# Sublayer boundaries by token tile in a float32 decoder stack on one core

## The chip, the cores and the metric

One core of a Trainium2 chip runs the whole program once. The metric is the device time of one execution in microseconds (us); the kernel before has a median of 2297.3 us over three runs (2290.16 to 2299.35).

## The reference, cut to what matters

256 tokens of width 1024 go through two layers of four sublayers each, and through a second block of two. Every sublayer reads a normed copy of x and adds its (normed) result:

```
for l in range(2):
    x = x + 0.5 * rms(swiglu(rms(x), gate, up, down))            # ffn1, d_ff 2816
    x = x +       rms(parallel_head_groups(rms(x), ...) @ w_out) # "mixer"
    x = x +       rms(memory_cross_attention(rms(x), rms(mem)))  # attention
    x = x + 0.5 * rms(swiglu(rms(x), gate, up, down))            # ffn2
# second block: x = x + mixer2(rms(x)); x = x + swiglu(rms(x), ...); out = rms(x)
```

All is float32. A norm needs the whole row of a token, so it can't begin before the last weight of the sublayer has been used, and the next sublayer can't begin before the norm; but tokens don't depend on each other here.

## The kernel before, in words

**Products.** The 256 tokens are two tiles of 128. Each product of float32 numbers is three matmuls of the rounded format float32r: both operands are split into a high part (rounded) and a low part (the rest), and `mm3` (L1489) issues high x high, high x low, low x high. Weights come in 297 *units* of 128 x 2048 floats (1 MB). There are two kinds on PE:

- a *projection unit* (`proj_T`, L1501): two outputs of 128 columns, eight depth tiles, three matmuls each: 48 matmuls, each with an own 128 x 128 weight load and 256 moving columns (both token tiles at once);
- a *row unit* (`proj_rows`, L1529): two depth tiles of a down or output projection; here the tokens are the stationary side, one token tile at a time, and the weights move 512 columns wide: 24 matmuls into banks 0 to 3 (two token tiles, two halves of the 1024 outputs).

**The weight ring.** SP loads unit n into `raw` (L304), ACT copies it to the rounded `whi` (`split`, L330), POOL subtracts the low part into `wlo` in four pieces (L318), PE waits for that (`unit`, L1495). The ring has three buffers of each. A load waits until POOL has finished the unit three back, a rounding copy until PE has finished the unit three back. Each engine works strictly in the order in which its program is written, so ACT's copies stand between its other tasks. In the feed-forward, chunks run in hardware loops (`Prog.loop`), and so do SP's and POOL's unit loops.

**A boundary between sublayers.** The last row unit signals `first_rows` when token tile 0 is complete and `unit_done` when tile 1 is. Then, tile by tile: ACT squares the two halves of the row sum from the banks with an accumulator and takes the root (`postnorm`, L379); DVE multiplies by the norm's weights, takes the reciprocal and adds into x (L876); ACT squares x and takes the root (`prenorm`, L364); DVE scales x into `ub` (L860, the instruction is L866); PE transposes `ub` in 16 blocks into banks 4 to 7 (`transposes`, L1545; an instruction is L1554), ordered so that a bank is complete only when both token tiles are in it; ACT copies the high parts to `uT` (`hi_parts`, L372) and DVE subtracts the low parts (`lo_parts`, L868). PE's first projection unit waits bank by bank for these. There are nine such boundaries, one of them (before the last feed-forward) without the post-norm, and a start without rows.

**The stages.** A feed-forward is 11 chunks of a gate unit, an up unit and a row unit, with the row unit one chunk late: 33 units. Between the gate and the up unit of chunk 1 in ffn1, the memory is normed and transposed (`memory_norm`, L448, L941). After the mixer's first six projections a convolution and the two recurrences follow, mostly on DVE.

## Time and profile before

| | |
|---|---|
| median of the runs | 2297.3 us |
| the profiled execution: its own time, its span | 2297.4 us, 2295.6 us |
| mean granted TensorE clock | 0.956 |
| busy: PE, weight loads, POOL, ACT, DVE | 2114.9, 1998.7, 1558.6, 1019.7, 873.6 us |
| DMA | 332 MB, mean 145 GB/s |

PE is the matmul side of TensorE, PEld its weight loads. A line number is that of the kernel file, and since `mm3` records every projection matmul, L1491 to L1493 stand for all of them. "idle before" a group is the time in which its engine stood still just ahead of it, with what ended that. A matmul's own length (0.28 us) is longer than the step from one start to the next (0.12 us), since matmuls overlap in the array; steps between starts tell what PE can do. In the windows, the granted clock is a mean: 1.00 is 2.4 GHz, and 0.5 would be 1.2 GHz throughout.

### The profile page before, as it was taken

What the parts mean: (1) busy time and instruction counts of PE and PEld (TensorE: products, weight loads), DVE (VectorE), ACT (ScalarE), POOL (GpSimd) and SP (SyncE); (2) the same over time, 40 slices, a digit from 0 to 9 for tenths busy, and PEclk for the clock granted to TensorE, in tenths of its full rate; (3) what the DMA queues carried; (4) which work ended last, traced back from release to release, by engine and by line L of the source; (5) the groups of instructions that cost most, each with busy time, mean ns of one, the idle gap of its engine ahead of it and who ended that gap; (6) DMA issues with size and microseconds to landing.
All of it is one profiled execution on the core that took longest, in us unless ns stands there. A gap on an engine that the chain in (4) does not pass through costs nothing.

```text
span 2295.6 us, 37553 instructions
## 1 busy us (share of the span) xinstructions
PE 2114.9 (92%) x15066; PEld 1998.7 (87%) x15066; DVE 873.6 (38%) x1451; ACT 1019.7 (44%) x1177; POOL 1558.6 (68%) x1192
## 2 busy tenths in 40 slices
PE   6998978988899989989799888999889999999998
PEld 6998978887699979979788876999878899998997
DVE  4112866553310040027765533110477765113101
ACT  5435454225434363344542154443545565534433
POOL 5987763306488869877643064889646667787896
PEclk9999989989899999999899898999999999999999
DMA  6555432204255545554321032455423334444552
GB/s 268 184 184 177 153 110 93 74 19 142 100 180 183 183 177 185 189 176 165 111 92 63 30 130 109 175 191 182 176 95 126 124 126 150 147 176 160 188 183 110
DMA packets 48341, 332.17 MB, mean 145 GB/s; under 512 B 5344, under 2 KB 6240, under 8 KB 9824
## 3 DMA queue, kind: packets, MB, share of 16 engines
q1 hardware_dynamic: 43760, 314.66, 38.2%
q10 hardware_dynamic: 4464, 15.80, 2.0%
q8 instruction: 91, 1.49, 0.3%
q14 instruction: 26, 0.21, 0.0%
HBM read 329.40 MB, written 1.05 MB: 144 GB/s over the span
## 4 chain that ended last, share of the span: by engine, by line
POOL 54%; issue 36%; PE 9%; POOLq 1%; DVE 0%; DVEq 0%; ACT 0%; ACTq 0%
POOL wlo L318 54%; PE bank L1491 3%; PE bank L1492 3%; PE bank L1493 3%; DVE arena L866 0%; POOLq L132 0%; POOLq L315 0%; POOLq L137 0%; DVE x L1471 0%; POOLq L318 0%; DVEq L865 0%; DVEq L1470 0%; ACT arena L328 0%; PE bank L1554 0%; DVE uT_lo L873 0%
## 5 line engine op out<-in xcount | busy, mean ns | idle before, releaser
L318 POOL TENSOR_TENSOR wlo<-raw,whi 128x512 fp32r<-128x512 f32 x1188 | 1558.4, 1348 | 718.8 <-ACT whi L328 718.1
L1491 PE MATMUL bank<-uT_hi,whi 128*128 128x256 f32 x2784 | 797.6, 286 | 5.8 <-POOL wlo L318 4.1
L1492 PE MATMUL bank<-uT_lo,whi 128*128 128x256 f32 x2784 | 792.3, 285 | 0.0
L1493 PE MATMUL bank<-uT_hi,wlo 128*128 128x256 f32 x2784 | 791.8, 284 | 0.0
L328 ACT ACTIVATE whi<-raw 128x2048 fp32r<-128x2048 f32 x297 | 566.4, 1908 | 199.0 <-PE bank L1493 196.8
L1491 PEld LDWEIGHTS bank<-uT_hi,whi 128*128 128x128 f32 x2784 | 539.1, 194 | 12.7 <-issue 7.7
L1492 PEld LDWEIGHTS bank<-uT_lo,whi 128*128 128x128 f32 x2784 | 538.9, 194 | 2.8 <-issue 1.0
L1493 PEld LDWEIGHTS bank<-uT_hi,wlo 128*128 128x128 f32 x2784 | 538.6, 193 | 0.0
L328 ACT ACTIVATE arena<-bank 128x512 f32<-128x512 f32 (+1 forms) x305 | 178.0, 590 | 569.1 <-PE bank L1493 434.7
L895 DVE TENSOR_TENSOR arena<-arena,bank 128x512 f32<-128x512 f32 x55 | 37.9, 689 | 742.0 <-PE bank L1493 742.0
L1491 PE MATMUL bank<-whi,uT_hi 128*128 128x256 f32 (+1 forms) x576 | 188.6, 327 | 24.2 <-DVE arena L973 13.3
L1492 PE MATMUL bank<-wlo,uT_hi 128*128 128x256 f32 (+1 forms) x576 | 184.9, 321 | 0.0
L1493 PE MATMUL bank<-whi,uT_lo 128*128 128x256 f32 (+1 forms) x576 | 184.3, 320 | 0.0
L1491 PE MATMUL bank<-whi,hT_hi 128*128 128x512 f32 x440 | 171.8, 390 | 0.0
L1492 PE MATMUL bank<-wlo,hT_hi 128*128 128x512 f32 x440 | 171.8, 390 | 0.0
L1493 PE MATMUL bank<-whi,hT_lo 128*128 128x512 f32 x440 | 171.2, 389 | 0.0
L1491 PEld LDWEIGHTS bank<-whi,uT_hi 128*128 128x128 f32 x576 | 115.3, 200 | 34.0 <-DVE arena L973 15.0
L328 ACT ACTIVATE hT_hi<-arena 128x512 fp32r<-128x512 f32 x55 | 34.8, 633 | 226.7 <-DVE arena L895 226.7
L1492 PEld LDWEIGHTS bank<-wlo,uT_hi 128*128 128x128 f32 x576 | 115.3, 200 | 6.3
L1493 PEld LDWEIGHTS bank<-whi,uT_lo 128*128 128x128 f32 x576 | 115.0, 200 | 6.4
L1554 PE MATMUL bank<-cst,arena 128*128 128x128 f32 x256 | 51.2, 379 | 75.2 <-DVE arena L866 72.8
L1554 PEld LDWEIGHTS bank<-cst,arena 128*128 128x128 f32 x256 | 44.1, 199 | 81.9 <-DVE arena L866 66.3
(253 smaller groups left out, 2627.1 us busy)
## 6 DMA issues: line engine op xcount, KB each, us to landing
raw<-in_w SPq DMA_DIRECT2D x297, 1024.0 KB, 4.8
rows<-in_rows ACTq DMA_DIRECT2D x23, 512.0 KB, 4.8
arena<-in_mem ACTq DMA_DIRECT2D x2, 1024.0 KB, 6.7
x<-in_x SPq DMA_DIRECT2D x1, 1024.0 KB, 7.1
out<-x SPq DMA_DIRECT2D x1, 1024.0 KB, 4.0
arena<-in_amask ACTq DMA_DIRECT2D x1, 768.0 KB, 8.7
cst<-in_cst SPq DMA_DIRECT2D x1, 452.0 KB, 13.4
arena<-in_lvl SPq DMA_DIRECT2D x1, 448.0 KB, 12.7
```

Source lines behind the costliest of these rows:

```text
L318: r = pool.tensor_tensor(wlo[s][:, k], raw[s][:, k], whi[s][:, k].bitcast(F32), ALU.subtract)
L328: return act.activation(o, i, f, **k)
L895: tt(hb[q], sg[q], bank[5 + 2 * q][:, :], ALU.mult).then_inc(sems["ff_product"], 1)
L1491: pe.matmul(o, l[0], r[0], start=start, stop=False)
L1492: pe.matmul(o, l[0], r[1], start=False, stop=False)
L1493: return pe.matmul(o, l[1], r[0], start=False, stop=stop)
L1554: r = pe.transpose(bank[b][:, k * SEQ + t * P:k * SEQ + (t + 1) * P], src[:, t, f:f + P], ident)
```

## The change

At every boundary the last two row units are run by token tile: both units for tile 0, then both for tile 1, with a signal per half (`last_rows`). ACT and DVE follow an order written out by hand (`boundary`), by halves of 512 columns and per tile; the post-norm's weights are multiplied in place in the banks. Each token tile gets its own transposes, high and low parts (banks 4, 5 for tile 0, 6, 7 for tile 1), and the first two projection units of the next stage are run by token tile as well (`first_pair`): first tile 0 in eight phases, the transposes of tile 1 among them, then tile 1. A phase is one 128 x 128 output block of the pair; the high phases issue the two matmuls that need only the high part of the tokens, the low phases the third.

Weights: `whi` gets a fourth buffer, `raw` a fifth, and `wlo` is written over `raw` in place. A load now waits until PE has finished the unit five back, a rounding copy until PE has finished the unit four back. All hardware loops are written out. The memory's norm is taken after chunk 1 and its transposes go into chunks 3 and 4. At the start, half of x and the first unit are loaded first; at the end, each token tile is stored on its own. In the second mixer the first convolution banks are 0, 1, 6 and the small projection uses bank 4.

```diff
+RING = 4
+LAND = 5
...
-raw = [sb(f"raw{i}", [P, UNIT]) for i in range(RING)]
 whi = [sb(f"whi{i}", [P, UNIT], F32R) for i in range(RING)]
-wlo = [sb(f"wlo{i}", [P, UNIT], F32R) for i in range(RING)]
+land0 = nc.sbuf_base
+sb("landing", [P, LAND * UNIT])
+raw = [nc.alloc_sbuf_tensor_at(f"raw{i}", [P, UNIT], F32, offset=land0 + 4 * UNIT * i) for i in range(LAND)]
+wlo = [nc.alloc_sbuf_tensor_at(f"wlo{i}", [P, UNIT], F32R, offset=land0 + 4 * UNIT * i) for i in range(LAND)]
...
+    sp.dma_start(x[:, 0, :], a["x"][:, 0, :]).then_inc(sems["x_in0"], 16)
+    sp.dma_start(raw[0][:], a["w"][0]).then_inc(sems["raw_landed0"], 16)
     sp.dma_start(cst[:, 0:P], a["cst"][:, 0:P]).then_inc(sems["ident_in"], 16)
-    sp.dma_start(x[:], a["x"]).then_inc(sems["x_in"], 16)
...
+    sp.dma_start(x[:, 1, :], a["x"][:, 1, :]).then_inc(sems["x_in1"], 16)
...
+    for n in range(3, N_UNITS):
+        if n >= LAND:
+            sp.wait_ge(sems["unit_done"], n - LAND + 1)
+        sp.dma_start(raw[n % LAND][:], a["w"][n]).then_inc(sems[f"raw_landed{n % LAND}"], 16)
+    for t in range(NT):
+        sp.wait_ge(sems["out_ready"], t + 1)
+        sp.dma_start(out[0, t * P:(t + 1) * P, :], x[:, t, :]).then_inc(sems["stored"], 16)
+    sp.wait_ge(sems["stored"], 16 * NT)
...
+    for n in range(N_UNITS):
+        pool.wait_ge(sems["w_hi"], p.count("w_hi"))
+        for c in range(0, UNIT, UNIT // 4):
+            k = slice(c, c + UNIT // 4)
+            r = pool.tensor_tensor(wlo[n % LAND][:, k], raw[n % LAND][:, k], whi[n % RING][:, k].bitcast(F32),
+                                   ALU.subtract)
+        r.then_inc(sems["w_lo"], 1)
...
-            s = n % RING
-            act.wait_ge(sems[f"raw_landed{s}"], p.count(f"raw_landed{s}", 16))
+            s, b = n % RING, n % LAND
+            act.wait_ge(sems[f"raw_landed{b}"], p.count(f"raw_landed{b}", 16))
             if n >= RING:
                 act.wait_ge(sems["unit_done"], p.value("unit_done", n - RING + 1))
-            fn(whi[s][:], raw[s][:], AF.Copy).then_inc(sems["w_hi"], 1)
+            fn(whi[s][:], raw[b][:], AF.Copy).then_inc(sems["w_hi"], 1)
...
+    def sum_root(t, c0, n, eps, ready, done, source):
+        for h in range(2):
+            ready(h)
+            r = fn(junk[:, h * 512:(h + 1) * 512], source(h), AF.Square,
+                   accum_out=st[:, c0 + 2 * h + t:c0 + 2 * h + t + 1])
+            if done == "rms_post":
+                r.then_inc(sems["squared"], 1)
+            act.drain()
+            if h == 0:
+                fn(st[:, c0 + 4 + t:c0 + 5 + t], st[:, c0 + t:c0 + t + 1], AF.Identity, scale=1.0 / n, bias=eps)
+        fn(st[:, c0 + 6 + t:c0 + 7 + t], st[:, c0 + 2 + t:c0 + 3 + t], AF.Sqrt, scale=1.0 / n,
+           bias=st[:, c0 + 4 + t:c0 + 5 + t]).then_inc(sems[done], 1)
...
+    def post_root(t, half, last):
+        def rows_ready(h):
+            if 2 * t + h < 3:
+                act.wait_ge(sems["rows_done"], p.count("rows_done"))
+            else:
+                act.wait_ge(sems["unit_done"], last + 1)
+        sum_root(t, 40, D * half * half, st[:, 60:61] if half == 1.0 else st[:, 61:62],
+                 rows_ready, "rms_post", lambda h: bank[2 * t + h][:, :])
...
+    def pre_root(t):
+        def x_ready(h):
+            b = 2 * t + h
+            act.wait_ge(sems[f"x_part{b}"], p.count(f"x_part{b}"))
+        sum_root(t, 48, D, st[:, 60:61], x_ready, "rms_pre", lambda h: x[:, t, h * 512:(h + 1) * 512])
...
+    def u_hi(t):
+        for h in range(2):
+            b = 4 + 2 * t + h
+            act.wait_ge(sems[f"act_bank{b}"], p.count(f"act_bank{b}"))
+            fn(uT[0][:, 4 * h:4 * h + 4, t * P:(t + 1) * P], bank[b][:, :].rearrange("p (a b) -> p a b", a=4), AF.Copy)\
+                .then_inc(sems["u_hi"], 1)
+    def boundary(half, last):
+        if half:
+            post_root(0, half, last)
+        pre_root(0)
+        if half:
+            post_root(1, half, last)
+        u_hi(0)
+        pre_root(1)
+        split()
+        u_hi(1)
+        split()
     def hi_parts(dst, banks):
...
+    def pre_scale(t, w):
+        r = st[:, 54 + t:55 + t]
+        dve.wait_ge(sems["rms_pre"], p.count("rms_pre"))
+        dve.reciprocal(r, r)
+        dve.drain()
+        for h in range(2):
+            c = slice(h * 512, (h + 1) * 512)
+            stt(ub[:, t, c], x[:, t, c], r, w[:, c], ALU.mult, ALU.mult).then_inc(sems["u_ready"], 1)
...
+    def post_weigh(t, w):
+        for h in range(2):
+            dve.wait_ge(sems["squared"], p.count("squared"))
+            b = bank[2 * t + h][:, :]
+            tt(b, b, w[:, h * 512:(h + 1) * 512], ALU.mult)
...
+    def post_add(t, h):
+        c = slice(h * 512, (h + 1) * 512)
+        stt(x[:, t, c], bank[2 * t + h][:, :], st[:, 46 + t:47 + t], x[:, t, c], ALU.mult, ALU.add)\
+            .then_inc(sems[f"x_part{2 * t + h}"], 1)
...
+    def boundary():
+        w_post, w_pre = use_row(), use_row()
+        post_weigh(0, w_post)
+        post_recip(0)
+        post_add(0, 0)
+        post_add(0, 1)
+        pre_scale(0, w_pre)
+        post_weigh(1, w_post)
+        u_lo(0, 0)
+        post_recip(1)
+        post_add(1, 0)
+        u_lo(0, 1)
+        post_add(1, 1)
+        pre_scale(1, w_pre)
+        u_lo(1, 0)
+        u_lo(1, 1)
+        p.skip("rows_done", 3)
...
+    def half_rows(w, src, k0, t, h, first=False, last=False):
+        for k in range(2):
+            c = slice(k * D + h * 512, k * D + (h + 1) * 512)
+            tk = slice(t * P, (t + 1) * P)
+            r = mm3(bank[2 * t + h][:, :], (src[0][:, k0 + k, tk], src[1][:, k0 + k, tk]),
+                    (w[0][:, c], w[1][:, c]), first and k == 0, last and k == 1)
+        return r
...
+    def last_rows(src, k0, ready):
+        w = [unit()]
+        for t in range(NT):
+            for j in range(2):
+                if t == 0:
+                    ready[j]()
+                    if j:
+                        w.append(unit())
+                for h in range(2):
+                    r = half_rows(w[j], src, k0[j], t, h, False, j == 1)
+                    if j == 1 and (t, h) != (1, 1):
+                        r.then_inc(sems["rows_done"], 1)
+                if t == 1 and j == 0:
+                    r.then_inc(sems["unit_done"], 1)
+        r.then_inc(sems["unit_done"], 1)
+    def u_transposes(t):
+        for h in range(2):
+            b = 4 + 2 * t + h
+            pe.wait_ge(sems["u_ready"], p.count("u_ready"))
+            acquire(b, "dve")
+            for k in range(4):
+                f = (4 * h + k) * P
+                r = pe.transpose(bank[b][:, k * P:(k + 1) * P], ub[:, t, f:f + P], ident)
+            r.then_inc(sems[f"act_bank{b}"], 1)
+    def hi_phase(w, b, t, j, arriving=False):
+        o = bank[b][:, j * SEQ + t * P:j * SEQ + (t + 1) * P]
+        for k in range(KT):
+            if arriving and k % 4 == 0:
+                pe.wait_ge(sems["u_hi"], p.count("u_hi"))
+            c = slice(k * 256 + j * P, k * 256 + (j + 1) * P)
+            r = uT[0][:, k, t * P:(t + 1) * P]
+            pe.matmul(o, w[0][:, c], r, start=k == 0, stop=False)
+            pe.matmul(o, w[1][:, c], r, start=False, stop=False)
+    def lo_phase(w, b, t, j, arriving=False):
+        o = bank[b][:, j * SEQ + t * P:j * SEQ + (t + 1) * P]
+        for k in range(KT):
+            if arriving and k % 4 == 0:
+                n = 4 + 2 * t + k // 4
+                pe.wait_ge(sems[f"dve_read{n}"], p.count(f"dve_read{n}"))
+                del last_reader[n]
+            c = slice(k * 256 + j * P, k * 256 + (j + 1) * P)
+            r = pe.matmul(o, w[0][:, c], uT[1][:, k, t * P:(t + 1) * P], start=False, stop=k == KT - 1)
+        return r
+    def first_pair(banks, readers):
+        a, b = banks
+        u_transposes(0)
+        wa = unit()
+        acquire(a, readers[0])
+        hi_phase(wa, a, 0, 0, True)
+        wb = unit()
+        acquire(b, readers[1])
+        hi_phase(wb, b, 0, 0)
+        lo_phase(wa, a, 0, 0, True)
+        hi_phase(wa, a, 0, 1)
+        lo_phase(wa, a, 0, 1)
+        lo_phase(wb, b, 0, 0)
+        hi_phase(wb, b, 0, 1)
+        u_transposes(1)
+        lo_phase(wb, b, 0, 1)
+        hi_phase(wa, a, 1, 0, True)
+        hi_phase(wb, b, 1, 0)
+        lo_phase(wa, a, 1, 0, True)
+        hi_phase(wa, a, 1, 1)
+        lo_phase(wa, a, 1, 1).then_inc(sems["unit_done"], 1)
+        lo_phase(wb, b, 1, 0)
+        hi_phase(wb, b, 1, 1)
+        lo_phase(wb, b, 1, 1).then_inc(sems["unit_done"], 1)
...
+    def ffn(memory=False):
+        n = state["ffn"]
+        state["ffn"] += 1
+        def h_ready():
             pe.wait_ge(sems["h_lo"], p.count("h_lo"))
...
+        first_pair((0, 1), (None, None))
+        for c in range(1, CH):
+            q = c % 2
+            mem = memory and c in (3, 4)
+            proj_T(4 + 2 * q, None, uT, wait=memory and c in (4, 5))
+            if mem:
+                pe.wait_ge(sems["ff_product"], n * CH + c)
+                memory_transposes(c - 3, (4, 6)[c - 3])
+            proj_T(5 + 2 * q, None, uT, wait=memory and c in (4, 5))
+            if c < CH - 1:
+                h_ready()
+                if c == 1:
+                    for b in (0, 1):
+                        last_reader.pop(b, None)
+                proj_rows(hT, 2 - 2 * q, c == 1)
+        q = (CH - 1) % 2
+        last_rows(hT, (2 - 2 * q, 2 * q), (h_ready, h_ready))
```

The other call sites follow: `boundary(...)` takes the place of `postnorm`, `prenorm` and `hi_parts`/`lo_parts` on ACT and DVE, and `last_rows` and `first_pair` that of the last two `proj_rows`, the transposes and the first two `proj_T` on PE. Ahead of the second block ACT issues three small loads (L674 to L676); they stood after the post-norm's work on ACT and now stand before it.

## Rows read from the trace of the kernel before

**Rows 1.** The page, busy time and share of the span by engine.

```profile
PE 2114.9 (92%) x15066; PEld 1998.7 (87%) x15066; DVE 873.6 (38%) x1451; ACT 1019.7 (44%) x1177; POOL 1558.6 (68%) x1192
```

**Rows 2.** The page, the chain that ended last: shares of the span by engine.

```profile
POOL 54%; issue 36%; PE 9%; POOLq 1%; DVE 0%; DVEq 0%; ACT 0%; ACTq 0%
```

**Rows 3.** One window (length, engines' busy us, PEclk): layer 0's second feed-forward.

```profile
630.00:816.70 186.70, 186.70 (x1320) 176.01 (x1320) 20.77 (x29) 77.52 (x65) 160.13 (x128) 1.00 0.51 181
```

**Rows 4.** Windows, sum: nine boundaries, rows' end to second projection unit's end.

```profile
sum 196.60, PE 140.35 PEld 134.84 DVE 89.95 ACT 101.20 POOL 114.00; mean PE 15.59 PEld 14.98 DVE 9.99 ACT 11.24 POOL 12.67
```

**Rows 5.** Windows: the same, to the first projection matmul; first and sum.

```profile
215.00:226.00 11.00, 3.82 (x17) 3.30 (x17) 9.08 (x13) 6.09 (x16) 5.97 (x4) 0.72 0.53 191
sum 90.90, PE 34.68 PEld 29.14 DVE 73.70 ACT 60.70 POOL 52.32; mean PE 3.85 PEld 3.24 DVE 8.19 ACT 6.74 POOL 5.81
```

**Rows 6.** Who waited for whom: us in total, times, longest.

```profile
PE bank L1554 <- DVE arena L866: 72.8, 15, 11.7
PE bank L1491 <- POOL wlo L318: 12.2, 6, 3.4
```

**Rows 7.** PE weight loads by form (shape, count, busy us, mean ns).

```profile
L1491 PEld LDWEIGHTS bank<-uT_hi,hT_hi 128*16 128x16 f32 x16 | 1.5, 94 | 0.3
L1491 PEld LDWEIGHTS bank<-uT_hi,hT_hi 128*32 128x32 f32 x8 | 0.9, 108 | 0.0
L1491 PEld LDWEIGHTS bank<-uT_hi,whi 128*128 128x128 f32 x2784 | 539.1, 194 | 12.7 <-issue 7.7 <-DVE uT_lo L873 2.1 <-POOL wlo L318 1.0
```

**Rows 8.** PE in order of time (start, length): steps of 256, of 512.

```profile
230.00 0.28 PE L1491 MATMUL bank<-uT_hi,whi 128*128 128x256 f32 x1
...
237.44 0.28 PE L1493 MATMUL bank<-uT_hi,wlo 128*128 128x256 f32 x1
...
209.77 0.39 PE L1492 MATMUL bank<-wlo,hT_hi 128*128 128x512 f32 x1
...
214.76 0.39 PE L1493 MATMUL bank<-whi,hT_lo 128*128 128x512 f32 x1
```

**Rows 9.** PE in order of time: 64-column matmuls; transposes at full clock.

```profile
395.88 1.06 PE L1766 MATMUL bank<-arena 128*128 128x64 f32 x8
396.77 1.06 PE L1760 MATMUL bank<-arena 128*128 128x64 f32 x8
...
2007.77 1.97 PE L1554 MATMUL bank<-cst,arena 128*128 128x128 f32 x16 [0.93 <-ACT arena L328]
```

**Rows 10.** ACT and DVE in order of time: layer 0, mixer to attention.

```profile
541.16 0.60 ACT L328 ACTIVATE arena<-bank 128x512 f32<-128x512 f32 x1 [0.71 <-PE bank L1493]
542.51 0.66 ACT L328 ACTIVATE st<-st 128x1 f32<-128x1 f32 x2
544.27 0.30 ACT L328 ACTIVATE st<-st 128x1 f32<-128x1 f32 x1
...
544.27 1.28 DVE L887 SCALAR_TENSOR_TENSOR x<-arena,st,x 128x1024 f32<-128x1024 f32 x1
...
549.48 1.57 ACT L328 ACTIVATE uT_hi<-bank 128x512 fp32r<-128x512 f32 x3 [2.37 <-PE bank L1554]
```

**Rows 11.** PE in order of time: around the memory transposes of layer 1.

```profile
844.89 0.28 PE L1493 MATMUL bank<-uT_hi,wlo 128*128 128x256 f32 x1
...
851.43 0.36 PE L1491 MATMUL bank<-uT_hi,whi 128*128 128x256 f32 x1
```

**Rows 12.** PE and POOL in order of time: the start.

```profile
18.29 0.36 PE L1491 MATMUL bank<-uT_hi,whi 128*128 128x256 f32 x1 [3.00 <-POOL wlo L318]
...
62.38 0.39 PE L1491 MATMUL bank<-uT_hi,whi 128*128 128x256 f32 x1 [0.81 <-POOL wlo L318]
...
13.18 14.97 POOL L318 TENSOR_TENSOR wlo<-raw,whi 128x512 fp32r<-128x512 f32 x12 [12.73 <-ACT whi L328]
```

**Rows 13.** PE in order of time: a wait in layer 0's mixer.

```profile
305.42 0.55 PE L1491 MATMUL bank<-whi,uT_hi 128*128 128x256 f32 x1 [3.33 <-POOL wlo L318]
```

**Rows 14.** DVE in order of time: the end.

```profile
2286.77 1.29 DVE L1460 TENSOR_TENSOR x<-bank,x 128x512 f32<-128x512 f32 x2 [1.43 <-PE bank L1493]
```

More of the change, by code:

```diff
@@ L606, in _ @@
                 root_table()
-                split_to(last)
-                postnorm(last, 1.0)
-                prenorm(x, "x_ready")
-                hi_parts(uT, (4, 5, 6, 7))
+                boundary(1.0, last)
                 row()
@@ new lines, in post_recip, with row_add @@
+            def post_recip(t):
+                r = st[:, 46 + t:47 + t]
+                dve.wait_ge(sems["rms_post"], p.count("rms_post"))
+                dve.reciprocal(r, r)
+                dve.drain()
+            def post_add(t, h):
+                c = slice(h * 512, (h + 1) * 512)
+                stt(x[:, t, c], bank[2 * t + h][:, :], st[:, 46 + t:47 + t], x[:, t, c], ALU.mult, ALU.add)\
+                    .then_inc(sems[f"x_part{2 * t + h}"], 1)
+            def row_add(t, h, last):
+                c = slice(h * 512, (h + 1) * 512)
+                if 2 * t + h < 3:
+                    dve.wait_ge(sems["rows_done"], p.count("rows_done"))
+                else:
+                    dve.wait_ge(sems["unit_done"], last + 1)
+                tt(x[:, t, c], bank[2 * t + h][:, :], x[:, t, c], ALU.add).then_inc(sems[f"x_part{2 * t + h}"], 1)
@@ L899, in chunk @@
                        hT[0][:, 2 * q:2 * q + 2, :].bitcast(F32), ALU.subtract).then_inc(sems["h_lo"], 1)
-                chunk(0, u0)
-                if between:
-                    between()
-                chunk(1, u0 + 2)
-                chunk(2, u0 + 5)
-                with p.loop((CH - 3) // 2, {"unit_done": 6, "silu_gate": 2, "h_hi": 2}):
-                    chunk(3, u0 + 8)
-                    chunk(4, u0 + 11)
-                return u0 + 32
+                    if memory and c == 1:
+                        memory_scale()
+                    if c == 4 and tables:
+                        tables()
             dve.memset(st[:, 60:61], EPS)
@@ L1534, in proj_rows @@
                         if first:
-                            acquire(2 * t + h, "dve")
-                        for k in range(2):
-                            c = slice(k * D + h * 512, k * D + (h + 1) * 512)
-                            tk = slice(t * P, (t + 1) * P)
-                            r = mm3(bank[2 * t + h][:, :], (src[0][:, k0 + k, tk], src[1][:, k0 + k, tk]),
-                                    (w[0][:, c], w[1][:, c]), first and k == 0, last and k == 1)
-                        if last and t == 0 and h == 1:
-                            r.then_inc(sems["first_rows"], 1)
```

424 lines of the change are left out of this document (167 added, 257 removed).

## The prediction, made before the result was known

> **What bounds the kernel now.** I read the busy table first: PE is busy 92% of the span [rows 1]. The chain of waits then names POOL for 54% [rows 2], which looks like a verdict on the weight splitting and is not. It is a ring: POOL waits for ACT's rounding copy, that copy for a finished unit on PE, and the chain runs back along whichever link released last. The stage decides it. A whole feed-forward stretch of 33 units (11 chunks: two wide units, one of rows) takes 186.7 us with PE busy all of it and POOL 160.1 [rows 3]; 22 x 5.76 + 11 x 5.45 = 186.7 is PE's own work (48 matmuls of 0.120 us, 24 of 0.227: 62 starts in 7.44 us and 22 in 4.99 [rows 8]). So PE sets the pace there, and PE waits for POOL only 12.2 us in all, in six places [rows 6]. What is left to win is where PE stands still. The largest such wait is for the scaled tokens (L866): 72.8 us in 15 places [rows 6].
>
> At the nine boundaries, from the end of the last row unit to the first projection matmul, 90.9 us pass, in which PE is busy 34.7 [rows 5]. In the first of them it stands still for 7 us and then takes 3.82 us for sixteen transposes and a matmul, the granted clock being 0.72 over the 11 us (part of it at the lower level, 1.2 GHz); at full clock sixteen take 1.97 [rows 5, 9]. With the two units behind it, the same nine stretches take 196.6 us [rows 4]. That sum is what the change rebuilds.
>
> **Part by part.** *Two units in token halves.* Half a unit is 128 columns, so a pair is no longer 96 matmuls of 256 columns but 192 of 128 (two units, two token tiles, two 128-column outputs, eight depths, three products). If a matmul cost its columns, nothing would be lost. But every one has its own 128x128 weight load. A load of 16 columns takes 94 ns, one of 32 takes 108 [rows 7]: 0.875 ns a column, so 112 ns for 128 (16 to 128 columns, 94 to 194 ns, says much the same), and the next load can't come sooner. The check is a run of matmuls with 128-column loads and only 64 moving columns: eight in 0.89 us, 0.111 us each [rows 9], though by columns they would need half of it. They are plain fp32 and not the rounded format. No row has a rounded matmul under 256 columns, so the price is bounded: from below 0.066 us (columns alone: the 256 to 512 slope, 0.107 per 256, plus the 0.013 that is left), from above 0.120 us, what the 256-column form costs now. I take 0.112, since the load rows are of the rounded format itself. A pair then takes 192 x 0.112 = 21.5 us instead of 11.5: **10.0 us more**, ten times.
>
> The Trainium skill, page "TensorE: Matmul & The Clock Gate", section "Back-to-back issue gap", puts a sustained stream of load and matmul pairs at about 81 ns for 128 columns. By that figure a pair would be 15.6 us, an estimate from the page, and the boundaries would win; the 64-column row above speaks against it here.
>
> *The last two row units by token tile.* Same 48 matmuls of 512, reordered: tile 0 is complete after 24 of them, so the other 24 (5.45 us) cover tile 0's norms. The chain for tile 0, counted from T, the end of the rows: the second square starts at T-5.3; square with its accumulator 0.69, root 0.30 [rows 10]; reciprocal and drain 0.25; two half adds of 0.65 (1.28 for a whole one [rows 10]); half square 0.69, root 0.30, reciprocal 0.25, first half scale 0.65. That ends near T-0.6: hidden. The adds can run 1.1 each where POOL works at the same time; that uses the 0.6 up. PE transposes tile 0 at T to T+0.9 (half of the sixteen [rows 9]). (Before the SSM stage three small loads are issued by ACT, 1.7 us, ahead of the post-norm now, so there the chain is 1.7 us late and the first matmul 1.0: counted below.) ACT, however, has tile 1's squares queued before the copy that PE needs: the last square can't start before T+0.2, its root ends at T+1.26, and the copy (0.6, 1.57 for three [rows 10]) at T+1.9. First projection matmul: **T+2.05**, with 1.1 us of PE idle. Bounds: T+0.9, nothing but the transposes, and T+10, as now. DVE's low parts of tile 0 stand behind its weighing of tile 1, which waits for the last square; they are ready at T+2.7 and T+4.2, and PE, which runs two high phases first, asks at T+5.6. Everything of tile 1 (adds, root, scale by T+7.4) lies under tile 0's 96 matmuls, 10.7 us; its eight transposes add 0.9 on PE.
>
> Sum of a boundary: 2.05 + 0.9 + 21.5 = 24.5 us, eight times; the ninth (no post-norm) 23.9, and 1.0 for the three loads: 220.9 against 196.6: **+24.3**. What is late next is all of the following stage: its first results come with the end of the pair.
>
> *Row unit of the last chunk.* Its low part must be ready after half a row unit (2.73 us) instead of a whole one; product, copy and subtraction end 2.6 us after the up-projection, so nothing, or 0.3 us.
>
> *Memory norm*, moved from between chunk 0 and 1 into chunks 3 and 4. In layer 1 it now costs PE 6.4 us between two units [rows 11]; in its new place only the 16 transposes remain, 1.8: **-4.6**. In layer 0 the same 1.8 are paid, but the start hides the rest (next).
>
> *Start.* Unit 0's low part is ready at 18.2, PE begins at 18.29 and reaches unit 6 at 62.38 [rows 12]; from there it runs at full rate. With half of x and the first weights loaded first, POOL can start some 3 us earlier, so PE begins at about 15.2, waits for unit 1 until 20.7 (5 us of POOL each [rows 12]), finishes the pair near 42 and starts unit 6 near 65.0: +2.6, with the memory transposes **+4.5**. Bounds 0 and +7.
>
> *Rings.* One more rounded copy and the low part over its own landing buffer put POOL one unit further ahead. That removes PE's later waits for POOL, of which the one at 305.42 (3.33 us) is typical [rows 13]: 12.2 in all [rows 6], less 3.0 and 0.8 at the start [rows 12]. Whether PE gains by it or meets a later wait for DVE I can't read off; I let it pass on whole: **-8.4**, bounds 0 and that. SP's loads now wait for the unit five back to be finished by PE and not for POOL's low part; a unit takes PE at least 5.45 us, so a load that lands within one unit still meets its copy: nothing, and if it is late, POOL's lead of a unit (5 us) is the cover.
>
> *Loops written out.* PE holds full rate through both the looped feed-forward and the straight mixer [rows 3, 8], so nothing; SP's and POOL's loops likewise.
>
> *Tail.* After the last matmul (2286.57) only half the add (0.65 of 1.29 [rows 14]) and a half square (0.4 less) remain, and half the output is on its way, for which I put 0.75: **-1.8**.
>
> Sum: +24.3 - 4.6 + 4.5 - 8.4 - 1.8 = **+14.0 us**. The profiled execution took 2297.4 us (span 2295.6), the median of the runs is 2297.3, so no correction: **2311 us**, 0.6% slower. A difference under about 0.5% (11.5 us) can't be told from none here.
>
> **Rivals.** *B, narrow matmuls stream by their columns* (the other side). Place: the ten pairs; it decides at about 0.105 us per matmul, below which the sum is no loss. At 0.066 the pairs give back 10 x 192 x 0.046 = 88 us: 2223. At 0.09 they give 42 us: 2269. For it: a load of 192 ns under matmuls 0.120 us apart shows that loads overlap, perhaps more deeply than the slope tells, and the wide matmuls never show the floor [rows 7, 8]. Against: the load slope and the 0.111 row [rows 7, 9]. By the 81 ns of that page of the Trainium skill it would be about 2252.
>
> *C, the halves don't overlap*: if tile 0's chain is late (POOL against DVE, ACT's order), PE stands still long enough to fall back to the lower clock, as in the present gaps [rows 5]. With a first matmul at T+6 and 2 us of half-rate loss: 9 x 6 = +54: 2365; half of that, 2338.
>
> *D, the extra matmuls are absorbed*: the deeper ring and the later waits (conv and softmax on DVE, which hold PE now) take up the 2.5 us of the five boundaries into mixer and attention: -13, no change: 2298. For it: PE does wait for DVE in those stretches. Against: DVE's work there starts from the second unit of the pair, so it moves along.
>
> **How the numbers follow.** My sum (A) 0.52, own range 2295 to 2328; B 0.19; C 0.13; D 0.16. Slower by over 0.5% (above 2309): 0.58 of A and all of C, 0.43. Within: 0.40 of A and three quarters of D, 0.33. Faster: the rest, 0.24. The range reaches from the middle of B's two times to C's weak form, 2246 to 2340, and leaves out the far halves of both; it takes in the bounds of start and rings.
>
> **What would show it.** Right: narrow matmuls 0.112 us apart, 128-column pairs of 21 to 22 us; first projection about 2 us behind the last row; stretches of 24 to 25 us where 22 stood; no half clock at boundaries; no PE wait on POOL after the start. Wrong: narrow spacing under 0.1 us (B), boundary gaps of 5 us or more with the clock down (C), or stretches as long as I say and yet no longer span (D).

## The result and the profile after

The changed kernel takes 2316.9 us (median of 4 runs, 2309.1 to 2325.3) against 2293.7 for the kernel before on the same chip: a ratio of 1.0104, 95% interval 1.0052 to 1.0155. It is slower by about 1%. The profiled execution took 2325.3 us (span 2323.2), the slowest of the four; that of before 2297.4 (span 2295.6). The two spans differ by 27.6 us, and the parts below add up to that. One execution of all that were timed, of the kernel with three rounded buffers, took 2965 us at a mean granted clock of 0.65 and stands in no median here.

The page of the changed kernel, busy time and then the shares of the chain:

```profile
PE 2206.0 (95%) x16026; PEld 2093.0 (90%) x16026; DVE 879.7 (38%) x1487; ACT 1031.6 (44%) x1243; POOL 1554.9 (67%) x1192
...
PE 79%; DVE 10%; ACT 4%; DVEq 3%; issue 1%; POOL 1%; ACTq 1%; DMA 0%; SPq 0%
```

Against [rows 1, 2] PE has 960 more matmuls (ten pairs, 96 more each) and 91 us more of busy time, and stands still for 117 us instead of 181 (span less busy). POOL's share of the chain is down from 54% to 1%. PE stands still less, as was meant, and the time is longer all the same: part of it is work that the halves add, part is a lower clock at the start.

**Boundaries.** The windows of the fourth boundary (T = 843.64 is the end of the rows): until the first projection matmul, two windows of narrow matmuls (128 moving columns), and the whole feed-forward behind it; then the sum of the nine windows from the rows' end to the pair's end. Columns: stretch, length, PE busy us (starts), granted clock, DMA share, GB/s.

```profile
843.64:845.72 2.08, 1.48 (x10) 1.00 1.01 386
845.72:854.50 8.78, 8.78 (x79) 1.00 0.25 105
854.50:868.03 13.53, 13.53 (x125) 1.00 0.59 212
868.03:1045.03 177.00, 177.00 (x1242) 1.00 0.52 186
...
sum 217.48, PE 213.53; mean PE 23.73
```

79 matmuls in 8.78 us are 0.111 us each; with tile 1's eight transposes the pair ends at T+24.39. Seven of the other eight boundaries end at T+24.20, the ninth at T+23.69; the nine add up to 217.5 us where [rows 4] had 196.6. The clock stays up where it was 0.72 [rows 5], and PE waits for the scaled tokens (now L858) 11.0 us instead of the 72.8 of [rows 6]; 9.9 of the 11.0 are the wait at the program's start. That idle time is really gone.

The fourth line holds layer 1's memory transposes, which now stand between busy matmuls: 177.00 us from the pair's end to the end of the rows, in which before took 181.74 with the 6.4 us stop of [rows 11].

**The start.** PE in order of time (start, length, line, form, and in brackets the wait before it and what ended it), then windows of the same stretch:

```profile
16.72 0.47 PE L1623 MATMUL bank<-uT_hi,whi 128*128 128x128 f32 x1 [4.87 <-POOL wlo L296]
...
22.07 0.48 PE L1623 MATMUL bank<-uT_hi,whi 128*128 128x128 f32 x1 [1.68 <-POOL wlo L296]
```

```profile
25.00:37.00 12.00, 12.00 (x58) 1.00 0.00 1
40.00:60.00 20.00, 20.00 (x95) 1.00 0.55 193
61.30:64.50 3.20, 3.20 (x16) 1.00 0.65 184
```

PE begins 1.6 us sooner than in [rows 12] (3.1 had been expected). But 58 matmuls in 12.0 us and 95 in 20.0 are 0.21 us each (0.213 from start to start), where the same shape takes 0.111 at the boundaries. I read that as the lower of the clock's two levels, 1.2 GHz, for the whole pair, to 61.3 us. Then wide matmuls (256 moving columns) begin, at 0.2 us too, and by 66.3 they step 0.120. (The clock column shows 1.00 here only for want of a record: the first entry of this trace's list of granted clocks, from which the column is made, begins at 66.3 us, at the upper level, just where the step falls. In the kernel before, which has records from 15.1 us on, and in an experiment below the column has 0.50 over a stretch in which wide matmuls step 0.2 us.) The first feed-forward of layer 0 ends at 240.5 us; before it ended at 215.0, which makes 25.6 us.

**What PE waits for**, the groups that speak to the rings (us in total, times, longest; the whole run, of after and then of before):

```profile
PE bank L1532 <- DVE arena L1019: 16.8, 2, 8.4
PE bank L1795 <- DVE gat L1087: 9.5, 2, 4.9
PE bank L1623 <- POOL wlo L296: 6.9, 3, 4.9
```

```profile
PE bank L1491 <- DVE arena L973: 13.3, 2, 6.7
PE bank L1666 <- DVE gat L1041: 5.8, 2, 2.9
```

Of PE's waits for POOL [rows 6] all but 0.3 us behind the start have gone. Two waits for DVE on the same lines of the computation have grown by 7.2 us in their place.

**The tail.** The last matmul starts at 2316.16, 7.0 us from the end of the span (before 2286.34 and 9.3).

```profile
2316.59 0.69 DVE L895 TENSOR_TENSOR x<-bank,x 128x512 f32<-128x512 f32 x1 [0.67 <-PE bank L1534]
```

One half addition is left there, where [rows 14] has two.

### The profile page after: what moved, and what is told of

Its sections match the earlier page's. It is cut to its first block, busy times and chain, and to the rows that moved or that the text cites. A ratio compares the mean times of both kernels' runs of the same rounds, so it can differ in the third digit from the quotient of the medians.

```text
span 2323.2 us, 37540 instructions
## 1 busy us (share of the span) xinstructions
PE 2206.0 (95%) x16026; PEld 2093.0 (90%) x16026; DVE 879.7 (38%) x1487; ACT 1031.6 (44%) x1243; POOL 1554.9 (67%) x1192
## 4 chain that ended last, share of the span: by engine, by line
PE 79%; DVE 10%; ACT 4%; DVEq 3%; issue 1%; POOL 1%; ACTq 1%; DMA 0%; SPq 0%
PE bank L1532 19%; PE bank L1533 19%; PE bank L1534 19%; PE bank L1623 3%; PE bank L1635 3%; PE bank L1624 3%; DVE arena L1034 3%; PE bank L1880 2%; PE bank L1895 2%; PE bank L1889 2%; ACT whi L307 1%; ACT arena L307 1%; POOL wlo L296 1%; DVEq L1036 1%; DVE arena L1313 1%
## 5 line engine op out<-in xcount | busy, mean ns | idle before, releaser
L1532 PE MATMUL bank<-uT_hi,whi 128*128 128x256 f32 x2464 | 705.5, 286 | 0.0
L1533 PE MATMUL bank<-uT_lo,whi 128*128 128x256 f32 x2464 | 701.1, 285 | 0.0
L1534 PE MATMUL bank<-uT_hi,wlo 128*128 128x256 f32 x2464 | 700.7, 284 | 0.0
L1533 PEld LDWEIGHTS bank<-uT_lo,whi 128*128 128x128 f32 x2464 | 477.0, 194 | 2.8 <-issue 1.0
L1532 PEld LDWEIGHTS bank<-uT_hi,whi 128*128 128x128 f32 x2464 | 476.9, 194 | 2.8 <-issue 1.0
L1534 PEld LDWEIGHTS bank<-uT_hi,wlo 128*128 128x128 f32 x2464 | 476.7, 193 | 0.0
L1623 PE MATMUL bank<-uT_hi,whi 128*128 128x128 f32 x640 | 158.4, 290 | 9.0 <-POOL wlo L296 6.9
L1624 PE MATMUL bank<-uT_hi,wlo 128*128 128x128 f32 x640 | 157.9, 289 | 0.0
L1623 PEld LDWEIGHTS bank<-uT_hi,whi 128*128 128x128 f32 x640 | 131.8, 206 | 11.5 <-POOL wlo L296 7.1
L1624 PEld LDWEIGHTS bank<-uT_hi,wlo 128*128 128x128 f32 x640 | 131.9, 206 | 0.0
```

The lines of the kernel that those rows point to most:

```text
L1532: pe.matmul(o, l[0], r[0], start=start, stop=False)
L1533: pe.matmul(o, l[0], r[1], start=False, stop=False)
L1534: return pe.matmul(o, l[1], r[0], start=False, stop=stop)
L1623: pe.matmul(o, w[0][:, c], r, start=k == 0, stop=False)
L1624: pe.matmul(o, w[1][:, c], r, start=False, stop=False)
```

## Experiments

Two things were open: what holds the start at the lower clock, and whether the halves earn anything at the boundaries (the rings and the price of a narrow matmul came after). A time with an interval or a range is a median beside the kernel before on the same chip (2298.9 and 2298.8 us in the two timed groups); a time without one is a single execution.

### The first pair of all in 256 columns

```diff
-                first_pair((0, 1), (None, None))
+                (first_pair if n else wide_pair)((0, 1), (None, None))
...
```

`wide_pair` transposes both tiles first and then runs the two units in the same order of phases, at 256 columns.

> The changed kernel (2316.9 us) with one edit: the very first pair of units, at the start of layer 0, in 256 columns again, after both tiles' transposes; the nine boundaries stay in halves. Theory S (the lost time of the start is the lower clock: all 192 narrow matmuls of that pair step 0.213 us, from 16.7 to 61 us): the wide pair starts when tile 1 is transposed and split (about 21 us) and steps 0.213 for a dozen matmuls and 0.120 after, so it ends near 35 instead of 61, the first feed-forward ends at 212 to 218 instead of 240.5, and the time is 2288 to 2296 us. Rival L (the new order of the loads or POOL's low parts hold the start back, whatever the shape of the matmuls): the feed-forward still ends at 233 or later, 2308 to 2318 us.

Measured: 2294.3 us, ratio 0.9989 (0.9974 to 1.0004): level with before, 22.6 us under the changed kernel's median; the profiled spans differ by 31.1. PE, windows of the start:

```profile
18.95:21.50 2.55, 2.55 (x14) 1.00 0.99 419
22.00:32.00 10.00, 9.79 (x81) 1.00 0.97 347
```

Some 0.2 us a matmul at first, 0.12 from about 22 on; the first feed-forward ends at 208.9 instead of 240.5 (212 to 218 had been expected), 6 us before that of the old kernel. This trace's first clock record begins at 21.5 us, at the upper level. Theory S holds, L falls. The boundaries are the same as in the changed kernel (217.5).

### Order, warm-up, break

Four experiments on the narrow first pair. First only the order changed, in `start_pair`, which takes the place of `first_pair` at the start alone: the first unit's tile 0 whole (48 matmuls) ahead of the second unit, so that PE needn't stop for the second low part.

```diff
+            def start_pair(banks, dummies):
...
+                wa = unit()
+                hi_phase(wa, a, 0, 0, True)
+                lo_phase(wa, a, 0, 0, True)
+                hi_phase(wa, a, 0, 1)
+                lo_phase(wa, a, 0, 1)
+                wb = unit()
...
```

> The changed kernel with the first pair of layer 0 still narrow, but the first unit's 48 matmuls of tile 0 before any of the second unit, which takes away the 1.7 us in which PE waits for the second unit's low part (20.4 to 22.07). Theory S (narrow matmuls that begin at the lower clock stay there): all of them still step 0.213, the pair ends at 58 to 60 instead of 61, the time falls by 0 to 2 us. Rival B (that break is what keeps the clock from rising): without it the step goes to 0.112 within some us, the pair ends near 40 and the time falls by some 18 us.

Measured: 2311.7 us; the pair stepped 0.213 until 38.9 and 0.111 from there.

```profile
25.00:35.00 10.00, 10.00 (x49) 1.00 0.01 2
39.00:47.00 8.00, 8.00 (x74) 1.00 0.94 337
```

The first feed-forward ends at 226.7. Neither theory had it right: the clock did rise while narrow matmuls ran, but 22 us after the first. Then the same with 24 dummies, wide matmuls whose result nobody reads, ahead of the pair:

```diff
+                if dummies:
+                    pe.wait_ge(sems["w_hi"], 1)
+                    for _ in range(dummies):
+                        pe.matmul(bank[7][:, 0:SEQ], whi[0][:, 0:P], whi[0][:, 0:SEQ], start=True, stop=True)
...
+                    start_pair((0, 1), 24)
```

> As the kernel with the order alone changed, and 24 matmuls of 256 columns on the first unit's rounded copy into a bank nobody reads, in the time in which PE waits for the first low part (11.9 to 16.7 us); nothing else. Theory S (only wide matmuls raise the clock here, and narrow ones hold it once it is up): the dummies step 0.213 and then 0.120, the pair's matmuls 0.112 from the first on, it ends near 40 instead of 61, and the time is about 20 us under the changed kernel's, near 2297. Rival E (so early in the program, or with matmuls so narrow, the clock is low whatever ran before): the pair still steps 0.213 and ends near 59, within 2 us of the changed kernel.

Measured: 2297.8 us. The dummies, and the narrow pair behind them:

```profile
12.00:14.80 2.80, 2.80 (x15) 1.00 1.00 422
15.00:16.50 1.50, 1.14 (x10) 1.00 1.04 377
17.00:30.00 13.00, 13.00 (x118) 1.00 0.48 194
```

The dummies go from 0.21 to 0.120 at 14.9, the pair steps 0.11 from 17 on, and the first feed-forward ends at 216.2 instead of 240.5. The order alone brought it to 226.7; 10.5 more come from work that nobody uses. In each of these traces the first clock record begins where the step falls, at 38.9 and at 14.9 us. So the loss at the start is the clock, and here the narrow matmuls behind the dummies kept the upper level (0.112 us a step from 17.0 to 39.2).

The late rise raised the question of the break. The changed kernel and the changed order were each run again:

> The changed kernel unchanged, for another profile of its start and more times: its runs lie between 2309 and 2325 us, and the kernel with the order alone changed raised the clock 22 us after its first narrow matmul, not only under the wide ones. If the moment of that rise varies from run to run, the profile shows the step of the first pair go to 0.112 at another time than 61 us, and the spans differ by as much as this moves the pair's end (the whole range is 0 to 21 us). If the break in the first pair fixes it, every run keeps 0.213 to the end of the pair and the spans lie within 3 us of one another.

> The kernel with the first pair's order alone changed, again, with times. If the moment at which the clock rises varies, its times spread as those of the changed kernel do, and its profile shows the rise elsewhere than at 38.4 us. If the order fixes it, the rise is again near 38 us and the times lie within 3 us of 2311.7.

Measured: the changed kernel 2323.2 us (2313.2 to 2325.5), again 0.213 to the end of the pair; the other order 2314.3 (2306.7 to 2319.1), its rise at 37.4. Two profiles of each kernel agree, so the moment seems to belong to the kernel; but the times of both spread by 12 us, more than either expectation allowed, and of the executions without a profile nothing shows the moment. Then the break alone, each way: taken out of the changed kernel, and put into the other order.

```diff
                 wa = unit()
+                wb = unit() if state["unit"] == 1 else None
...
-                wb = unit()
+                wb = wb or unit()
...
```

> The changed kernel, its first pair in its own order, but PE waits for the low parts of both units before the first matmul: it begins at 22.1 and not at 16.7, and has no break. In two profiles of the changed order (with its break at 20.0 to 22.1) the step stayed 0.213 to the end of the pair; in two of the order with the first unit's tile 0 first and no break it went to 0.111 at 37.5 and 38.9. If the break decides, the step goes to 0.111 here too, some 21 us after the beginning, near 43, and the pair ends near 53. If the order decides, the step stays 0.213 to the end of the pair at 63 or 64.

```diff
                 hi_phase(wa, a, 0, 0, True)
+                pe.wait_ge(sems["raw_landed4"], 16)
                 lo_phase(wa, a, 0, 0, True)
...
```

> The counterpart: the order with the first unit's tile 0 first, and a wait for the fifth weight buffer to land behind the first sixteen matmuls, so that the break stands where the changed kernel has it (from 20.1 to about 22 or 23). If the break decides, the step stays 0.213 to the end of the pair at about 61. If the order decides, it goes to 0.111 near 38 to 41 in spite of the break.

Measured: 2328.5 and 2327.4 us; neither rises before the pair ends (first the kernel without the break, then the one with it):

```profile
43.00:63.00 20.00, 20.00 (x96) 1.00 0.54 192
```

```profile
41.00:60.00 19.00, 19.00 (x92) 1.00 0.53 187
```

The break doesn't decide alone (without it, but begun at 22.1, no rise in 42 us), nor does the order (with a break of 4 us, no rise). What let the one kernel rise at 38 us stays open. Both of its rises come within 2 us of the end of tile 1's eight transposes (35.6 to 37.1), but the other profiles have these transposes too, and no rise behind them. What the record holds: in all six profiles in which the narrow pair began at the lower level it stayed there for 20 us or more, and in every profile in which 256-column matmuls began there at the start the step was down to 0.120 within 5 us.

### All pairs in 256 columns

The same `wide_pair` at all ten first pairs; everything else stays as changed.

```diff
-                first_pair((0, 1), (None, None))
+                wide_pair((0, 1), (None, None))
...
-                first_pair((0, 1), ("conv_in", "conv_in"))
+                wide_pair((0, 1), ("conv_in", "conv_in"))
...
```

> The changed kernel with all ten first pairs in 256 columns, each after both tiles' transposes; the last two row units stay in the order of the tiles, the rings, the memory norm and the tail stay as changed. Theory N (a narrow matmul costs what a wide one does, so what PE does of tile 0 in the gap is all paid again for tile 1): from the end of the rows to the end of the pair 8.0 us until tile 1 is scaled, about 1.3 for transposes and the copy, 11.5 for the pair: 20.5 to 22.5 us instead of 24.2, so over the nine 15 to 33 us less than with the start alone made wide: 2255 to 2280 us. Rival G (the halves do pay: they cover the wait and keep the clock up, and the loss lies elsewhere): without them PE stands still for 8 us, the clock falls, the stretches take 24 us or more, and the time is that of the start alone, 2288 to 2300 us, or more.

Measured: 2270.7 us, ratio 0.9885 (0.9865 to 0.9904): 23.7 us less than with the start alone wide. The fourth boundary (T = 806.19):

```profile
806.19:815.47 9.28, 3.37 (x17) 0.84 0.44 183
815.47:819.30 3.83, 3.83 (x19) 0.50 0.66 169
819.30:828.74 9.44, 9.44 (x80) 1.00 0.64 243
```

And the sums of the nine windows: from the rows' end to the first projection matmul, and to the pair's end.

```profile
sum 78.44, PE 29.80; mean PE 3.31
...
sum 196.43, PE 147.79; mean PE 16.42
```

PE stands still for 6 of the first 9.3 us, the clock falls, and 19 wide matmuls go at the lower level. Even so the pair ends at T+22.55, and the nine stretches add up to 196.5 us, what they were before the change (196.6). Theory N holds in size; of G, the fall of the clock is real, and costs less than the halves do. So at the boundaries the halves cost 21.0 us (217.5 - 196.5). The order of the rows does bring something: the first projection matmul comes 12.5 us sooner over the nine (78.4 for the 90.9 of [rows 5]). But 130 of the 864 wide matmuls behind it step 0.21 us instead of 0.120, and that makes some 12 us lost to the lower clock, where the pairs of before lost 1: the gain is taken back.

### The first unit alone in halves

Against the all-wide kernel (one of the four call sites, and the heart of `mixed_pair`):

```diff
-                wide_pair((0, 1), (None, None))
+                (mixed_pair if n else wide_pair)((0, 1), (None, None))
...
+                for t in range(NT):
+                    if t:
+                        u_transposes(1)
+                    hi_phase(w, a, t, 0, True)
+                    lo_phase(w, a, t, 0, True)
+                    hi_phase(w, a, t, 1)
+                    r = lo_phase(w, a, t, 1)
+                r.then_inc(sems["unit_done"], 1)
+                proj_T(b, readers[1], uT)
```

> The kernel with all pairs wide (2270.7 us), and at the nine boundaries the first unit alone in halves again: tile 0 (48 narrow matmuls) in the gap, then tile 1's transposes and 48 narrow ones, then the second unit in 256 columns. Theory N (a narrow matmul costs what a wide one does: tile 0's work in the gap is free, tile 1's costs 48 x 0.112 = 5.4 where the wide unit costs 5.8; what is won is only the clock, which doesn't fall): first projection at T+1.9, tile 1 scaled at T+8, its copy near T+9.2, then 5.4 + 5.8: 20.2 to 21.0 us from the end of the rows, against 21.8 on average with all wide and 24.2 with both units in halves: 2255 to 2266 us, under both kernels. Rival (halves cost their time wherever they are): 22.2 or more, 2272 us or more.

Measured: 2250.4 us (2247.7 to 2250.7), ratio 0.9795 (0.977 to 0.9819): faster than both kernels, 66 us under the changed one's first median and 73 under that of its second group, on the same chip. The fourth boundary (T = 797.67):

```profile
797.67:799.77 2.10, 1.48 (x9) 1.00 0.98 402
799.77:805.10 5.33, 5.24 (x45) 1.00 0.41 171
805.10:806.40 1.30, 1.30 (x13) 1.00 0.00 0
806.40:812.10 5.70, 5.45 (x50) 1.00 0.79 247
812.10:817.97 5.87, 5.87 (x51) 1.00 0.77 300
...
sum 179.23, PE 172.91; mean PE 19.21
```

The last line is the sum of the nine windows; the five above it are the gap, tile 0 of the first unit in the time in which PE used to stand still, the transposes and the start of tile 1, the rest of it, and the second unit wide. The clock holds, and the nine stretches add up to 179.2 us, 19.9 on average (20.2 to 21.0 had been expected, and 2255 to 2266 us): 17 under all wide, 38 under both units in halves. The rival falls; of theory N the work is right and the gain was put too low. About twelve of the 17 are the lower clock of the wide pairs, which doesn't come up here: a unit in halves costs about what a wide one does (tile 1's 48 matmuls of 0.112 us make 5.4, the wide unit 5.8). Tile 0 fits the gap until tile 1 is there; the second unit's halves did not, and each matmul of theirs was paid. Whether dummies in the gap would win the same 12 us with the pair all wide was not run.

### Three rounded buffers

The all-wide kernel with one rounded buffer less:

```diff
-RING = 4
+RING = 3
...
-                    split(2)
+                    split()
...
```

> The kernel with all pairs wide (2270.7 us), with three rounded weight buffers instead of four and one split less at the start (so that every split keeps its place); five landing buffers stay. Theory R (the fourth buffer is what took PE's waits for POOL out of mixer and attention): those waits come back and with them some 8 to 12 us: 2278 to 2283 us. Rival (PE meets a wait for DVE anyway, the gain in those stages is from elsewhere): 2269 to 2274 us.

Measured: 2281.7 us (2277.2 to 2285.4), ratio 0.9936 (0.9912 to 0.9959), 11 us more. PE's waits for POOL, against 0.8 us in one place with four:

```profile
PE bank L1532 <- POOL wlo L296: 11.0, 5, 3.7
PE bank L1676 <- POOL wlo L296: 7.3, 10, 1.2
```

The time is in theory R's range, and the waits are back: the first line is those of [rows 13], two of 2.9 and 3.7 us in the mixers and 4.4 in the second mixer. The second is the wide pair itself, whose second unit has its low part too late; the boundaries take 201.2 us, 4.7 more. But the profiled executions differ by 6.5 us only, and the five stages of the mixers, attentions and second mixer, between the boundaries, by 1.8. Their windows' sums, with four buffers and with three:

```profile
sum 1155.46, PE 1065.50; mean PE 213.10
...
sum 1157.23, PE 1061.20; mean PE 212.24
```

PE stands still there for 6.1 us more (length less busy), not for the 11.0 of its waits for POOL: in the two mixers a wait for DVE (gat) shrinks from 9.4 to 4.5, as the rival had it. And the same matmuls are busy 4.3 us less, a part that varies without any edit too (see the rings below). So R is right that the waits come back; in these stages 6.1 of their 11.0 us are PE standing still longer.

### The price of a narrow matmul by itself

Behind the last row unit of the kernel above with one unit in halves, into a bank nobody reads:

```diff
+            for wc, mc in ((128, 64), (64, 128), (32, 128), (128, 128), (128, 256)):
+                for _ in range(32):
+                    pe.matmul(bank[7][0:wc, 0:mc], whi[0][:, 0:wc], whi[0][:, 0:mc], start=True, stop=True)
```

> The kernel with the first unit alone in halves (2250.4 us), and behind its last row unit, where the clock is up, five times 32 matmuls on a rounded weight buffer into a bank nobody reads: weights of 128, 64, 32, 128, 128 columns under 64, 128, 128, 128, 256 moving columns. Theory W (a narrow matmul waits for its own weight load, 0.875 ns a weight column and some 80 ns): steps of 0.11, 0.13 or less (by the load rows 0.136 for 64 weight columns if the load alone counted, so no more than the columns allow), 0.108, 0.11, 0.12: the 64 moving columns cost what 128 do. Rival K (they stream by their moving columns): 0.04, 0.066, 0.066, 0.066, 0.12. Rival F (a floor of some 0.11 for any matmul of this format, whatever its load): 0.11 four times and 0.12. The added 160 matmuls take 16 to 18 us beside the last additions, so the time is some 8 to 11 us longer.

Measured: 2262.8 us, 12.5 more than without them (8 to 11 had been expected). The five runs in this order, of the second a stretch at either level of the clock:

```profile
2244.05:2247.40 3.35, 3.35 (x33) 1.00 0.07 27
2247.55:2247.80 0.25, 0.25 (x7) 1.00 0.96 393
2248.20:2250.60 2.40, 2.40 (x25) 0.50 0.65 256
2251.40:2252.80 1.40, 1.40 (x27) 1.00 0.04 15
2252.90:2256.30 3.40, 3.40 (x34) 1.00 0.00 0
2256.50:2260.20 3.70, 3.70 (x32) 1.00 0.00 0
```

From start to start, weights of 128 columns: 0.112 us under 64 moving columns, 0.112 under 128, 0.120 under 256. Weights of 32 columns under 128: 0.060. K falls (64 moving columns save nothing), F falls (0.060 is under its floor), W stands for 128. For 32 and 64 its numbers as written were wrong: they took the whole duration of one load (94, 108 ns [rows 7]), and the steps of 0.060 are well under it. What fits all five runs is the larger of two slopes, 0.875 ns a weight column (0.112 us for 128, 0.028 for 32) and 0.47 ns a moving column (0.120 for 256, 0.060 for 128). For 64 there are only four steps at the upper level, 0.058 to 0.068 us; the other 28 took 0.107 with the clock at 0.50.

## Why the prediction was right, and where it was not

2311 was forecast and 2316.9 measured, slower by 1%, inside a range of 94 us. The sum was made of parts (profiled executions). One is off by 21 us; two are 3.5 us better than forecast:

| term | forecast, us | measured, us |
|---|---|---|
| nine boundaries | +24.3 | +20.8 |
| start, layer 0's first feed-forward | +4.5 | +25.6 |
| memory norm, layer 1 | -4.6 | -4.7 |
| rings: mixers, attention, second mixer | -8.4 | -11.9 |
| tail | -1.8 | -2.2 |
| sum | +14.0 | +27.6 |

**The step that failed is the start.** Its working took the pair "near 42", which is 0.112 us a matmul from 20.7 on: the price at the upper clock, for matmuls that begin after 16 us with little work. It has no step for the clock and gives no reason for that; its bounds are 0 to +7. The kernel before goes through the same start with 256-column matmuls and leaves the lower level within 4 us (windows of before, from 18.3 us on):

```profile
18.30:21.90 3.60, 3.60 (x18) 0.53 0.99 386
22.00:37.00 15.00, 15.00 (x127) 1.00 0.83 318
```

In the changed kernel 192 narrow ones were through before it rose. With the other order and the clock raised by dummies the stage ends at 216.2, +1.3, inside these bounds. So the mechanism left out was the clock, worth some 24 us, and it sits in a stretch where the clock column shows nothing. PE also began 1.6 us sooner instead of 3.1.

**What was luck.** With the start at its forecast +4.5 the measured parts add up to +6.5 us, less than the 11.5 that the prediction called too little to tell from none; the kernel with the start made wide is level with before. That the changed kernel came out clearly slower, as forecast, is owed to the one term that was wrong. What the forecast earned is the boundaries' cost and its mechanism.

**The boundaries** came by the steps given. The price of 0.112 was measured as 0.111 to 0.112, alone and in the pairs; rival B is out, and moving columns below 256 are worth next to nothing under 128-column weights. The page "TensorE: Matmul & The Clock Gate" of the Trainium skill, section "Back-to-back issue gap", has about 81 ns for 128 columns; no run here shows it, and the measurement decides. First projection T+1.9 for T+2.05; pair with its transposes 22.3 for 22.4. The ninth was 23.69 for 23.9, and the 1.0 us for the three loads ahead of the second mixer didn't show (24.20 there too). The 3.5 us too many are these differences and the rounding of 24.45 to 24.5.

**Rival C** (halves that don't overlap) didn't happen; its ground, the clock in the gap, is what all wide shows. **Rival D** (absorbed) neither. The five stages behind the mixers' and attentions' boundaries did get shorter, by 11.9 us in all, about what D asked for; but they don't follow the boundaries. With the start alone wide the nine boundaries take 217.5 us and these stages sum to

```profile
sum 1155.92, PE 1066.63; mean PE 213.33
```

and with all pairs wide the boundaries take 21 us less and the stages the same, 1155.46.

**The rings** were passed on whole, -8.4 with 0 as the other bound; the stages gave 11.9, outside it. The windows of these five stages (from pair's end to rows' end; attention of layer 0 second, of layer 1 fourth), of after:

```profile
264.73:562.14 297.41, 267.49 (x2016) 0.95 0.26 92
586.34:644.12 57.78, 54.01 (x274) 0.91 0.30 105
1069.23:1370.39 301.16, 270.45 (x2016) 0.93 0.25 90
1394.59:1449.81 55.22, 51.40 (x274) 0.97 0.32 109
1673.50:2117.40 443.90, 422.00 (x3224) 0.97 0.39 137
```

and their sum in before:

```profile
sum 1167.42, PE 1073.88; mean PE 214.78
```

After they sum to 1155.47, PE busy 1065.35. The same matmuls are busy 8.5 us less, which goes with the granted clock (0.93, 0.91, 0.93, 0.91, 0.97 in before), and PE stands still 3.4 us less. That is the waiting: 8.3 us for POOL gone, 7.2 of it back as waits for DVE, as the prediction said it couldn't read off; two other waits for DVE fell by 2.1. The clock part varies without any edit: layer 0's attention took 57.78 us at 0.91 here and 53.56 at 1.00 in the second profile of the same kernel. So of the 11.9 only the 3.4 of standing still can be put down to the change, and even that only loosely. The kernel with three rounded buffers points the same way: with four, once the pairs are wide, these stages are 1.8 us shorter in the profiles (6.1 less of standing still), and the boundaries 4.7. What kept the clock up for longer in these stages stays open; the fifth landing buffer and the loops were not run alone.

**At nothing** were put the loops written out, the last chunk's row unit and SP's loads. The three feed-forwards without memory work took 175.2 to 175.3 us from the pair's end to the end of the rows, before and after, so all three hold.

## What to carry to other kernels

A matmul behind its own 128-column weight load cost the same under 64 and 128 moving columns and nearly the same under 256 (0.112, 0.112, 0.120 us), so work cut into token halves costs nearly double; it pays only for as much of it as runs where PE stood still anyway, and most of what it won here was that the clock didn't fall in the gap. What has both halves at hand should be wide. Before adding work to fill a gap, count what has to be done after the gap: here the nine boundaries take 196 us with no unit in halves, 179 with one and 217 with two. And a stage's price per matmul holds at one clock: look at the steps at the program's start; here wide matmuls in the first stretch, or dummies in a wait, took the loss away.

## Unexpected of the hardware

- PE was busy without a pause from 22.4 to 61.3 us with narrow matmuls and eight transposes, and the step stayed 0.213 all the time; behind them, in 256-column ones, it fell to 0.120 by 66.3. At the boundaries the same narrow matmuls, begun at the upper level, ran 22 us nine times at 1.00.
- The upper level can be lost under busy matmuls too: behind 32 matmuls of 64 moving columns, back to back, the column went to 0.50 within the next run (64-column weights, 128 moving), and was back at 1.00 by 2251.4, in the run of 32-column weights, without a pause between. The cause was not looked for.
- Twenty-four matmuls whose result nobody reads, put into a wait, made the program's first stage 10 us shorter than the same order without them, and 24 us shorter than the changed kernel's.
